# Dilated attention issued by pairs of heads from the first pair on, and turnings of probability blocks moved inside weight chunks

## The chip, the cores and the metric

The kernel runs on the 8 cores of one Trainium2 chip, one launch, no traffic between the cores. Core c owns 128 of the 1024 tokens: half of the sequence and one of four residues. The metric is the device time of the slowest core in microseconds (us), the median of several runs.

## The reference, cut to what matters

One decoder layer on x (1024 tokens, width 1024), all in float32:

```
h = RMSNorm(x);  q/k/v of 3 dilated groups, q/k/v of the sliding window, 2 gate pre-activations = h @ W_in
A = dilated attention: groups (window, dilation) = (128,1), (512,4), (2048,16), 8 heads, mixed by softmax_g(lse_g)
B = sliding-window attention (128), 8 query heads, 2 key heads, learned sinks
x += (sigmoid(gA) * (A @ W_a) + sigmoid(gB) * (B @ W_b)) @ W_out
x += CrossAttn(RMSNorm(x), RMSNorm(mem))        (4 heads, 256 memory tokens)
x += relu(RMSNorm(x) @ W1)^2 @ W2
out = RMSNorm(x)
```

## The kernel before

**Weights.** All weights are 85 chunks of 1 MB, in the order of use (`V1, K1, KVS, QS, QD, K2, K3, V2, V3, GATE, KX, BRANCH, ...`). Each chunk c is loaded by SyncE into a raw slot, copied by ScalarE to a float32r high part (`split_hi`, two copies of 128x1024) and reduced by VectorE to a low part (`split_lo`, two subtractions). TensorE multiplies high by high, high by low and low by high. The ring of split chunks holds three (`W_RING`): `split_hi(c)` waits until TensorE is through with chunk c-3.

**Order of the work.** Nothing is scheduled by a planner: each engine's instructions stand in the order in which the code of that engine is written, and semaphores tie them. ScalarE and VectorE each have one list, so what is written behind an instruction that waits does not start before it.

**One 512-column product.** `half_panel` runs half of the 1024 rows of the weights against one block of tokens: 4 steps of two products with the high part, then 4 products with the low part, 12 matmuls of 128x512. `pair_chunk` (K2, K3, V2, V3) runs it twice, for the block of past tokens and for the core's own; `own_chunk` (gate chunks) once. `between` puts other work in front of step `at`.

**Turnings.** A block that must stand the other way round is turned by TensorE into bank 5 or 6 (4 products of 128x128 with the identity), which alternate through the list `TURNS`. `turn(name)` waits until ScalarE has copied out the turning two places earlier (`tr_act`), and, where that one is split into high and low, until VectorE has subtracted (`tr_lo`). The list around the change reads k2_0, k2_1, sw1, sw2, k3_0, k3_1, sw3, m0a, m0b, m1a, m1b, d0A, d0B, d1A, d1B, d2A ...: k2 and k3 are rotated keys, sw the sliding-window probabilities of query block j, m the normed memory tokens, dN the dilated probabilities of head N (A four squares, B two).

**Sliding window, query block j.** `swa_scores(j)` on TensorE, `swa_max(j)` on VectorE, `swa_exp(j)` on ScalarE, `swa_norm(j)` on VectorE, `swa_turn(j)` on TensorE, `swa_turned(j)` (the copy into pT) on ScalarE, `swa_weighted(j)` on TensorE. ScalarE's list at the change is: copies of k2_0 and k2_1, `swa_turned(1)`, `swa_exp(2)`, `split_hi(K3 + 3)`, `swa_turned(2)`, `swa_exp(3)`, `split_hi(V2 + 2)`, copies of k3_0 and k3_1, `swa_turned(3)`. VectorE's is: `swa_max(2)`, `swa_norm(2)`, `split_lo(K3 + 3)`, rotation of k3_0 and of k3_1, `swa_max(3)`, `swa_norm(3)`.

**Dilated heads, beside the 8 gate chunks (21 to 28).** For head u the same steps are `dil_scores`, `dil_max`, `dil_exp`, `dil_norm`, `dil_turn`, `dil_turned`; `dil_weighted` takes a pair. Scores need 64 of the array's 128 rows: an even head uses the first 64, an odd one the others. Heads 2 to 7 have their scores issued by pairs, heads 0 and 1 singly. `mem_parts(i)` copies (ScalarE) and subtracts (VectorE) the turnings m0 or m1. `gate_add` reads bank 0 after two gate chunks; the next gate chunk waits for it (`gate_read`).

Of the kernel before, what the change touches and what calls it, by code (L numbers as in the profile page):

```python
# [54 lines left out]
PAIRS = 4  # L55
# [91 lines left out]
def hybrid_block(nc, x_turned, x_own, mem, pos, weights, g_mix, g_mem, g_cross, g_mlp, g_final, gate_bias, sink_rows,  # L147
                 dil_mask, swa_mask, freq, identity, out):
    ctx = ExitStack()
    with ctx:  # L150
# [214 lines left out]
        def _(act):  # L365
# [174 lines left out]
            def dil_exp(u):  # L540
                act.wait_ge(dneg, u + 1)
                t = sp[:, u % 2, :]
                act.activation(t, t, ACT.Exp, bias=neg_d[:, u:u + 1], scale=SCALE,
                               accum_out=den_d[:, u:u + 1]).then_inc(dexp, 1)
# [8 lines left out]
            def mem_parts(i):  # L553
                for b in range(2):
                    turned_k(f"m{i}{'ab'[b]}", mem_hi, 4 * b, slice(i * P, i * P + P))

            for u in range(8):
                if u == 0:
                    mem_parts(0)
                    dil_exp(0)  # L560
                    mem_parts(1)
                split_hi(GATE + u + 2)
                if u and u % 2 == 0:
                    dil_exp(u)
                    dil_exp(u + 1)
                dil_turned(u)
                if u == 0:
                    dil_exp(1)

            def mem_key(i):  # L570
                act.wait_ge(w_used, KX[i] + 1)
# [149 lines left out]
        def _(dve):  # L721
# [14 lines left out]
            def split_lo(c, between=None):  # L736
                for b, cols in enumerate((slice(0, CW // 2), slice(CW // 2, CW))):
                    if b and between is not None:
                        between()
                    dve.wait_ge(w_hi, 2 * c + b + 1)  # L740
                    dve.tensor_tensor(w_lo_t[c % W_RING][:, cols], raw[RAW_SLOT[c]][:, cols],  # L741
                                      w_hi_t[c % W_RING][:, cols].bitcast(F32), ALU.subtract).then_inc(w_lo_v, 1)
# [217 lines left out]

            def dil_max(u):

                dve.wait_ge(ds_done, u + 1 if u < 2 else u // 2 + 2)

                dve.wait_ge(tr_done, TURN[f"d{u - 2}B" if u >= 2 else "sw3"] + 1)
                for b, (n, w0, w) in enumerate(((0, 0, 2 * WIN), (1, 2 * WIN, WIN))):
                    src = bank[DIL_BANKS[u % 2][b]]
                    dve.tensor_tensor_reduce(sp[:, u % 2, w0:w0 + w], src[:, 0:w], dmask[:, w0:w0 + w], 1.0, LOWEST, ALU.add,
                                             ALU.max, mx_d[:, u, n:n + 1]).then_inc(dmax, 1)
                dve.wait_ge(dmax, 2 * u + 2)  # L970
                dve.tensor_scalar(neg_d[:, u:u + 1], mx_d[:, u, 0:1], mx_d[:, u, 1:2], -SCALE, ALU.max, ALU.mult)\
                    .then_inc(dneg, 1)

            def dil_norm(u):

                dve.wait_ge(dexp, u + 1)
                chain(dve.reciprocal(den_d[:, u:u + 1], den_d[:, u:u + 1]))
                dve.tensor_scalar(sp[:, u % 2, :], sp[:, u % 2, :], den_d[:, u:u + 1], None, ALU.mult).then_inc(dnorm, 1)

            def mem_parts(i):  # L980
                for b in range(2):
                    turned_low_k(f"m{i}{'ab'[b]}", mem_lo, mem_hi, 4 * b, slice(i * P, i * P + P))

            def gate_add(u):

                n = u // 2
                dve.wait_ge(w_used, GATE + u + 1)
                dve.wait_ge(bias_in, 16)
                g = gates[:, n * NCOL:n * NCOL + NCOL]
                dve.scalar_tensor_tensor(out=g, in0=bank[0][:, :], scalar=rs[:, OWN:OWN + 1], in1=g, op0=ALU.mult,  # L990
                                         op1=ALU.add).then_inc(gate_read, 1)

            dil_max(0)
            mem_parts(0)
            dil_norm(0)
            mem_parts(1)
            dil_max(1)
            split_lo(GATE + 2, lambda: dil_norm(1))
            gate_add(1)
            split_lo(GATE + 3)  # L1000
            for u in range(1, 8):
                if u > 1:
# [140 lines left out]
        def _(pe):  # L1143
# [157 lines left out]
                    near_key(t + 3)  # L1301


            def own_chunk(c, dst, part):
                half_panel(c, dst, own_hi, own_lo, part).then_inc(w_used, 1)

            def rotated(name, turn_no):
                pe.wait_ge(rot_done, ROPE[name] + 1)
# [22 lines left out]
            rotated("q1", 7)  # L1331


            def pair_chunk(c, banks, part, free=None, signal=False):
                for b, (hi, lo) in enumerate(((past_hi, past_lo), (own_hi, own_lo))):
                    if free is not None:
                        pe.wait_ge(*free[b])
                    ins = half_panel(c, bank[banks[b]][:, :], hi, lo, part)
                    if part and b == 0:
                        ins.then_inc(acc_done, 1)  # L1340
                ins.then_inc(w_used, 1)
# [36 lines left out]
            rotated("k2_1", 10)  # L1378
            swa_scores(2)
            swa_weighted(0)  # L1380
            swa_turn(1)
            pair_chunk(K3 + 1, (0, 1), 1)
            swa_scores(3)
            swa_turn(2)
            swa_weighted(1)
# [13 lines left out]

            def dil_scores(heads):  # L1400

                if heads[0] < 2:

                    pe.wait_ge(*((smax, 8), (v_out, 14))[heads[0]])
                    pe.wait_ge(tr_act, TURN["k3_1"] + 1)
                else:

                    pe.wait_ge(dmax, 2 * heads[0])
                pair = heads[0] // 2
                for g, keys in enumerate((k2T, k3T)):  # L1410
                    for u in heads:
                        r = rows_of(u)
                        pe.matmul(bank[DIL_BANKS[u % 2][0]][:, g * WIN:g * WIN + WIN], qT[r, 4 * (g + 1) + pair, :],
                                  keys[r, pair, :], start=True, stop=True)

                for u in heads:
                    r = rows_of(u)
                    for j in range(4):
                        ins = pe.matmul(bank[DIL_BANKS[u % 2][1]][32 * j:32 * j + 32, 0:WIN], qT[r, pair, 32 * j:32 * j + 32],
                                        k1T[r, pair, j * P:j * P + WIN], start=True, stop=True)  # L1420
                ins.then_inc(ds_done, 1)
# [26 lines left out]
                                        pT[:, u % 2, base:base + last - first], start=False, stop=t == NEAR - 1)  # L1448
                ins.then_inc(dpv, 1)

            dil_scores([0])
            for b in range(2):
                norm_turn(f"m0{'ab'[b]}", xn[0], b, XN_M[0])
            for u in range(2 * PAIRS):
                if u == 0:
                    pe.wait_ge(v_out, 12)
                elif u % 2 == 0:
                    pe.wait_ge(gate_read, u // 2)
                own_chunk(GATE + u, bank[0][:, :], u % 2)
                if u == 0:  # L1460
                    for b in range(2):
                        norm_turn(f"m1{'ab'[b]}", xn[1], b, XN_M[1])
                    dil_scores([1])
                elif u % 2 == 0:
                    dil_weighted(u // 2 - 1)
                dil_turn(u)
                if u % 2 and u < 7:
                    dil_scores([u + 1, u + 2])


            def mem_free(n):
# [287 lines left out]
```

## Time and profile before

| | |
|---|---|
| median of 3 runs | 408.02 us (407.83 to 408.65) |
| profiled execution, slowest core (core 5) | 408.98 us, span 407.2 us |
| spans of the 8 cores | 405.0 to 407.2 us |
| TensorE, VectorE, ScalarE busy | 397.0, 312.6, 271.6 us |
| weights and inputs read | 97.74 MB, 241 GB/s over the span |

The span runs from the first to the last instruction of the core. A matmul's recorded duration reaches into the next one's, so that what a matmul costs in a row is read from the distance of starts, not from its duration. All times below are microseconds from the span's start on core 5.

### The profile page before, as it was taken

The page shows a single profiled execution, that of the slowest core. Times are in us where ns is not written, and L with a number is a line of the kernel's source. Part 1 is how long each engine was busy: PE and PEld are TensorE (multiplying, and loading weights), DVE is VectorE, ACT ScalarE, POOL GpSimd, SP SyncE. Part 2 cuts the span into 40 slices and gives each one's busy share as a digit, 9 for nine tenths or more (in the row PEclk, how much of TensorE's full clock was granted, in tenths as well). Part 3 has the DMA queues.
Part 4 walks back from the last instruction along what each step waited for, and adds up shares of the span by engine and source line. Part 5 has one row for each costly group of instructions (what it writes and reads, how often), then busy time and mean ns, then how long its engine had stood idle before and what let it go on. Part 6 is the DMA issues. An engine that isn't in the chain of part 4 may idle for free.

```text
span 407.2 us, 5856 instructions; the slowest of 8 cores (405.0 to 407.2 us)
## 1 busy us (share of the span) xinstructions
PE 397.0 (97%) x2293; PEld 332.3 (82%) x2293; DVE 312.6 (77%) x445; ACT 271.6 (67%) x366; POOL 3.2 (1%) x7
## 2 busy tenths in 40 slices
PE   7999999999999999999999999999999999999993
PEld 3888888988877777777799898989988888888773
DVE  1798867469987847799863889874379988897886
ACT  3783714267656494977792857886569988876872
POOL 0020000000000000000000000000000000000000
PEclk9999999999999999999999999999999999999998
DMA  7999340069995825766579999988548999999931
GB/s 190 336 303 331 117 139 0 2 185 301 296 274 202 293 103 205 208 208 207 208 238 319 343 335 311 310 312 262 170 154 303 307 330 331 344 336 334 344 147 52
DMA packets 17051, 98.64 MB, mean 242 GB/s; under 512 B 2304, under 2 KB 3584, under 8 KB 6144
## 3 DMA queue, kind: packets, MB, share of 16 engines
q1 hardware_dynamic: 16592, 97.55, 73.2%
q10 hardware_dynamic: 432, 0.73, 0.5%
q8 instruction: 18, 0.29, 0.3%
q14 instruction: 9, 0.07, 0.1%
HBM read 97.74 MB, written 0.52 MB: 241 GB/s over the span
## 4 chain that ended last, share of the span: by engine, by line
PE 75%; DVE 10%; DMA 9%; ACT 3%; issue 1%; SPq 0%; DVEq 0%; ACTq 0%
PE bank L1193 12%; PE bank L1200 12%; PE bank L1195 10%; DMA raw<-in_weights 9%; DVE w_lo L741 6%; PE bank L1161 5%; PE bank L1176 5%; PE bank L1177 5%; PE bank L1180 5%; PE bank L1487 2%; PE bank L1489 2%; PE bank L1488 2%; PE bank L1206 2%; PE bank L1239 2%; PE bank L1242 2%; PE bank L1245 2%
## 5 line engine op out<-in xcount | busy, mean ns | idle before, releaser
L741 DVE TENSOR_TENSOR w_lo<-raw,w_hi 128x1024 fp32r<-128x1024 f32 x168 | 197.2, 1221 | 42.4 <-ACT w_hi L381 41.0
L381 ACT ACTIVATE w_hi<-raw 128x1024 fp32r<-128x1024 f32 x168 | 167.9, 1053 | 36.6 <-DMA raw<-in_weights 12.2
L1193 PE MATMUL bank<-w_hi,own_hi 128*128 128x512 f32 x208 | 79.7, 401 | 0.0
L1195 PE MATMUL bank<-w_hi,own_lo 128*128 128x512 f32 x176 | 68.8, 391 | 0.0
L1200 PE MATMUL bank<-w_lo,own_hi 128*128 128x512 f32 x208 | 55.8, 390 | 0.0
L1200 PEld LDWEIGHTS bank<-w_lo,own_hi 128*128 128x128 f32 x208 | 39.0, 188 | 8.3
L1193 PEld LDWEIGHTS bank<-w_hi,own_hi 128*128 128x128 f32 x208 | 38.9, 188 | 8.5 <-issue 1.2
L1195 PEld LDWEIGHTS bank<-w_hi,own_lo 128*128 128x128 f32 x176 | 33.1, 188 | 6.3
L1176 PE MATMUL bank<-w_hi,mem_hi 128*128 128x256 f32 x64 | 18.5, 289 | 0.0
L1487 PE MATMUL bank<-mem_hi,w_hi 128*128 128x256 f32 x64 | 18.4, 287 | 0.0
L869 DVE TENSOR_TENSOR rope_a<-bank,cos_t 128x512 f32<-128x512 f32 (+1 forms) x18 | 10.4, 577 | 10.3 <-PE bank L1180 7.0
L1177 PE MATMUL bank<-w_lo,mem_hi 128*128 128x256 f32 x64 | 18.1, 283 | 0.0
L1489 PE MATMUL bank<-mem_hi,w_lo 128*128 128x256 f32 x64 | 18.1, 283 | 0.0
L1180 PE MATMUL bank<-w_hi,mem_lo 128*128 128x256 f32 x64 | 18.1, 283 | 0.0
L1488 PE MATMUL bank<-mem_lo,w_hi 128*128 128x256 f32 x64 | 18.1, 283 | 0.0
L1633 PE MATMUL bank<-w_hi,hT_hi 128*128 128x512 f32 (+1 forms) x68 | 17.5, 380 | 0.4 <-ACT hT_hi L391 0.4
L1638 PE MATMUL bank<-w_hi,hT_lo 128*128 128x512 f32 (+1 forms) x68 | 17.5, 378 | 0.3 <-DVE hT_lo L789 0.3
L1642 PE MATMUL bank<-w_lo,hT_hi 128*128 128x512 f32 (+1 forms) x68 | 17.3, 377 | 0.0
L391 ACT ACTIVATE pT<-bank 128x512 f32<-128x512 f32 (+1 forms) x20 | 9.4, 514 | 10.7 <-PE bank L1161 10.7
L1193 PE MATMUL bank<-w_hi,act_hi 128*128 128x512 f32 x40 | 15.8, 394 | 0.0
L1176 PE MATMUL bank<-w_hi,act_hi 128*128 128x256 f32 (+1 forms) x50 | 15.7, 313 | 0.0
L1195 PE MATMUL bank<-w_hi,act_lo 128*128 128x512 f32 x40 | 15.6, 390 | 0.0
(210 smaller groups left out, 684.2 us busy)
## 6 DMA issues: line engine op xcount, KB each, us to landing
raw<-in_weights SPq DMA_DIRECT2D x84, 1024.0 KB, 9.8
x_feat<-in_x_turned SPq DMA_DIRECT2D x8, 320.0 KB, 10.7
gates<-in_gate_bias SPq DMA_DIRECT2D x1, 1024.0 KB, 9.9
raw<-in_weights SPq DMA_DIRECT2D x1, 768.0 KB, 9.0
past_raw<-in_x_turned SPq DMA_DIRECT2D x1, 512.0 KB, 14.2
gain<-in_g_mem SPq DMA_DIRECT2D x1, 512.0 KB, 11.3
gain<-in_g_cross SPq DMA_DIRECT2D x1, 512.0 KB, 13.8
mem_tile<-in_mem SPq DMA_DIRECT2D x1, 512.0 KB, 15.4
```

The costliest lines, as they stand in the source:

```text
L381: act.activation(w_hi_t[c % W_RING][:, cols], raw[RAW_SLOT[c]][:, cols], ACT.Copy).then_inc(w_hi, 1)
L741: dve.tensor_tensor(w_lo_t[c % W_RING][:, cols], raw[RAW_SLOT[c]][:, cols], w_hi_t[c % W_RING][:, cols].bitcast(F32), ALU.subtract).then_i ...
L1161: ins = pe.transpose(b[:, n * P:n * P + P], src, ident[:, :])
L1176: pe.matmul(dst, hi, whi, start=first, stop=False)
L1177: pe.matmul(dst, hi, wlo, start=False, stop=False)
L1180: return pe.matmul(dst, lo, whi, start=False, stop=last)
L1193: pe.matmul(dst, hi[:, 4 * part + k, :], whi, start=part == 0 and k == 0, stop=False)
L1195: pe.matmul(dst, lo[:, 4 * part + k, :], whi, start=False, stop=False)
L1200: ins = pe.matmul(dst, hi[:, 4 * part + k, :], rows(c, k)[1], start=False, stop=low_ready is None and part == 1 and k == 3)
L1487: pe.matmul(dst, whi[:, cols], mem_hi[:, k, :], start=k == 0, stop=False)
L1488: pe.matmul(dst, whi[:, cols], mem_lo[:, k, :], start=False, stop=False)
L1489: ins = pe.matmul(dst, wlo[:, cols], mem_hi[:, k, :], start=False, stop=k == KD - 1)
```

## The change

Five things are written differently. (1) `swa_turn(1)` no longer stands ahead of chunk K3+1 but between the two blocks of that chunk. (2) The scores of heads 0 and 1 are one `dil_scores([0, 1])`, put behind the first step of gate chunk 21, and wait for what both needed. (3) On VectorE `mem_parts(0)` comes ahead of `dil_max(0)`, and `mem_parts(1)` behind `dil_norm(1)`; on ScalarE `dil_exp(1)` comes ahead of `mem_parts(1)`. (4) The turning of each even head stands behind the first step of the next gate chunk instead of ahead of it. (5) The first `gate_add` stands inside `split_lo(GATE + 2)` instead of behind it. Waits and counts follow; the matmuls of the weights stay as they are.

```diff
--- before.py
+++ after.py
@@ ScalarE @@
                 if u == 0:
                     mem_parts(0)
                     dil_exp(0)
+                    dil_exp(1)
                     mem_parts(1)
                 split_hi(GATE + u + 2)
...
                 dil_turned(u)
-                if u == 0:
-                    dil_exp(1)
@@ VectorE @@
             def dil_max(u):
 
-                dve.wait_ge(ds_done, u + 1 if u < 2 else u // 2 + 2)
+                dve.wait_ge(ds_done, u // 2 + 1)
...
+            mem_parts(0)
             dil_max(0)
-            mem_parts(0)
+            dil_max(1)
             dil_norm(0)
+            dil_norm(1)
             mem_parts(1)
-            dil_max(1)
-            split_lo(GATE + 2, lambda: dil_norm(1))
-            gate_add(1)
+            split_lo(GATE + 2, lambda: gate_add(1))
             split_lo(GATE + 3)
@@ TensorE @@
-            def own_chunk(c, dst, part):
-                half_panel(c, dst, own_hi, own_lo, part).then_inc(w_used, 1)
+            def own_chunk(c, dst, part, between=None):
+                half_panel(c, dst, own_hi, own_lo, part, between, 1).then_inc(w_used, 1)
...
-            def pair_chunk(c, banks, part, free=None, signal=False):
+            def pair_chunk(c, banks, part, free=None, between=None):
                 for b, (hi, lo) in enumerate(((past_hi, past_lo), (own_hi, own_lo))):
+                    if b and between is not None:
+                        between()
...
             swa_weighted(0)
-            swa_turn(1)
-            pair_chunk(K3 + 1, (0, 1), 1)
+            pair_chunk(K3 + 1, (0, 1), 1, between=lambda: swa_turn(1))
             swa_scores(3)
...
-                if heads[0] < 2:
-
-                    pe.wait_ge(*((smax, 8), (v_out, 14))[heads[0]])
+                if heads[0] == 0:
+
+                    pe.wait_ge(smax, 8)
+                    pe.wait_ge(v_out, 14)
                     pe.wait_ge(tr_act, TURN["k3_1"] + 1)
...
-            dil_scores([0])
             for b in range(2):
                 norm_turn(f"m0{'ab'[b]}", xn[0], b, XN_M[0])
-            for u in range(2 * PAIRS):
+            for u in range(0, 2 * PAIRS, 2):
                 if u == 0:
                     pe.wait_ge(v_out, 12)
-                elif u % 2 == 0:
+                else:
                     pe.wait_ge(gate_read, u // 2)
-                own_chunk(GATE + u, bank[0][:, :], u % 2)
+                own_chunk(GATE + u, bank[0][:, :], 0, (lambda: dil_scores([0, 1])) if u == 0 else None)
                 if u == 0:
                     for b in range(2):
                         norm_turn(f"m1{'ab'[b]}", xn[1], b, XN_M[1])
-                    dil_scores([1])
-                elif u % 2 == 0:
+                else:
                     dil_weighted(u // 2 - 1)
-                dil_turn(u)
-                if u % 2 and u < 7:
-                    dil_scores([u + 1, u + 2])
+                own_chunk(GATE + u + 1, bank[0][:, :], 1, lambda: dil_turn(u))
+                dil_turn(u + 1)
+                if u < 6:
+                    dil_scores([u + 2, u + 3])
```

The first place is TensorE's order around chunk K3+1, where `ident,sp` into bank5 is the turning sw1. Before, it stands between the weighted sums of query block 0 (`pT,vs`) and the block of past tokens:

```order
L1352 MATMUL bank4<-ksT,qsT 128x256 [waits smax]
L1352 MATMUL bank7<-ksT,qsT 128x256
L1365 MATMUL bank3<-pT,vs 64x128 [waits tr_act]
L1365 MATMUL bank3<-pT,vs 64x128 x3
L1161 MATMUL bank5<-ident,sp 128x128 [waits tr_act,snorm]
L1161 MATMUL bank5<-ident,sp 128x128 x3
L1193 MATMUL bank0<-w_hi1,past_hi 128x512 [waits w_hi]
L1195 MATMUL bank0<-w_hi1,past_lo 128x512
```

In the changed kernel it stands behind the last product of the past block, and ahead of the own block:

```order
L1199 MATMUL bank0<-w_lo1,past_hi 128x512 [waits w_lo_v]
L1199 MATMUL bank0<-w_lo1,past_hi 128x512
L1199 MATMUL bank0<-w_lo1,past_hi 128x512 [waits w_lo_v]
L1199 MATMUL bank0<-w_lo1,past_hi 128x512
L1160 MATMUL bank5<-ident,sp 128x128 [waits tr_act,snorm]
L1160 MATMUL bank5<-ident,sp 128x128 x3
L1192 MATMUL bank1<-w_hi1,own_hi 128x512 [waits w_hi]
L1194 MATMUL bank1<-w_hi1,own_lo 128x512
```

The second place is VectorE's order at the start of the dilated heads, where `mem_lo` is the subtraction of a memory turning, `sp,mx_d` the maximum over a head's scores and `sp<-sp,den_d` its norm. Before:

```order
L741 TENSOR_TENSOR w_lo1<-raw1,w_hi1 128x1024 [waits w_hi] x2
L968 ISA sp,mx_d<-bank4,dmask 128x512 [waits tr_done,ds_done]
L968 ISA mx_d 128x1
L968 ISA sp,mx_d<-bank7,dmask 128x256
L968 ISA mx_d 128x1
L971 TENSOR_SCALAR neg_d<-mx_d 128x1 [waits dmax]
L789 TENSOR_TENSOR mem_lo<-bank6,mem_hi 128x4x128 [waits tr_act]
L789 TENSOR_TENSOR mem_lo<-bank5,mem_hi 128x4x128 [waits tr_act]
L977 RECIPROCAL den_d<-den_d 128x1 [waits dexp]
L978 TENSOR_SCALAR sp<-sp,den_d 128x768 [waits dv]
L789 TENSOR_TENSOR mem_lo<-bank6,mem_hi 128x4x128 [waits tr_act]
L789 TENSOR_TENSOR mem_lo<-bank5,mem_hi 128x4x128 [waits tr_act]
```

In the changed kernel the subtractions of m1 (the second pair of `mem_lo`) stand behind the norms of both heads:

```order
L970 TENSOR_SCALAR neg_d<-mx_d 128x1 [waits dmax]
L967 ISA sp,mx_d<-bank1,dmask 128x512 [waits tr_done,ds_done]
L967 ISA mx_d 128x1
L967 ISA sp,mx_d<-bank2,dmask 128x256
L967 ISA mx_d 128x1
L970 TENSOR_SCALAR neg_d<-mx_d 128x1 [waits dmax]
L976 RECIPROCAL den_d<-den_d 128x1 [waits dexp]
L977 TENSOR_SCALAR sp<-sp,den_d 128x768 [waits dv]
L976 RECIPROCAL den_d<-den_d 128x1 [waits dexp]
L977 TENSOR_SCALAR sp<-sp,den_d 128x768 [waits dv]
L788 TENSOR_TENSOR mem_lo<-bank6,mem_hi 128x4x128 [waits tr_act]
L788 TENSOR_TENSOR mem_lo<-bank5,mem_hi 128x4x128 [waits tr_act]
```

The third place is TensorE's order at the start of gate chunk 22, behind the turnings of m1 (`ident,xn_both`) and with head 0's turning as `ident,sp`. Before, scores of head 1 come first, then the turning, then the chunk:

```order
L1413 MATMUL bank1<-k2T,qT 128x256 [waits tr_act,v_out]
L1413 MATMUL bank1<-k3T,qT 128x256
L1419 MATMUL bank2<-k1T,qT 32x256 x4
L1161 MATMUL bank6<-ident,sp 128x128 [waits tr_lo,tr_act,dnorm]
L1161 MATMUL bank6<-ident,sp 128x128 x3
L1161 MATMUL bank5<-ident,sp 128x128 [waits tr_lo,tr_act]
L1161 MATMUL bank5<-ident,sp 128x128
L1193 MATMUL bank0<-w_hi1,own_hi 128x512 [waits w_hi]
```

In the changed kernel one step of the chunk stands ahead of the turning, and the scores of head 1 are gone from here:

```order
L1160 MATMUL bank5<-ident,xn_both 128x128 [waits tr_lo,tr_act,xn_done]
L1160 MATMUL bank5<-ident,xn_both 128x128 x3
L1192 MATMUL bank0<-w_hi1,own_hi 128x512 [waits w_hi]
L1194 MATMUL bank0<-w_hi1,own_lo 128x512
L1160 MATMUL bank6<-ident,sp 128x128 [waits tr_lo,tr_act,dnorm]
L1160 MATMUL bank6<-ident,sp 128x128 x3
L1160 MATMUL bank5<-ident,sp 128x128 [waits tr_lo,tr_act]
L1160 MATMUL bank5<-ident,sp 128x128
```

Both ways the first turning of head 0 waits for `tr_lo`, the subtraction of m1a.

## Rows read from the trace of the kernel before

**Rows 1.** The page's first part: TensorE's busy time, share, instructions

```profile
PE 397.0 (97%) x2293; PEld 332.3 (82%) x2293; DVE 312.6 (77%) x445; ACT 271.6 (67%) x366; POOL 3.2 (1%) x7
```

**Rows 2.** The waits of TensorE over the span: total, times, longest

```profile
PE bank L1161 <- ACT k2T L391: 0.6, 1, 0.6
```

**Rows 3.** Timeline, TensorE, chunks K3+1 to V3+1: start, duration, what, [idle before]

```profile
127.21 0.66 PE L1365 MATMUL bank<-pT,vs 128*64 128x128 f32 x8
128.51 0.63 PE L1161 MATMUL bank<-ident,sp 128*128 128x128 f32 x4 [0.64 <-ACT k2T L391]
...
131.74 0.39 PE L1193 MATMUL bank<-w_hi,own_hi 128*128 128x512 f32 x1
...
134.55 0.70 PE L1352 MATMUL bank<-ksT,qsT 64*128 64x256 f32 x4
...
142.94 0.66 PE L1365 MATMUL bank<-pT,vs 128*64 128x128 f32 x8
143.53 0.66 PE L1161 MATMUL bank<-ident,sp 128*128 128x128 f32 x4
...
149.59 0.66 PE L1365 MATMUL bank<-pT,vs 128*64 128x128 f32 x8
...
153.07 0.39 PE L1193 MATMUL bank<-w_hi,own_hi 128*128 128x512 f32 x1
...
155.79 0.39 PE L1193 MATMUL bank<-w_hi,past_hi 128*128 128x512 f32 x1
```

**Rows 4.** Timeline, ScalarE, 127 to 144: copies of turnings and exponentials

```profile
127.79 1.05 ACT L391 ACTIVATE k2T<-bank 128x512 f32<-128x512 f32 x2
129.17 0.60 ACT L391 ACTIVATE pT<-bank 128x512 f32<-128x512 f32 x1 [0.32 <-PE bank L1161]
130.33 0.51 ACT L494 ACTIVATE sp<-sp,neg_s 128x257 f32<-128x257 f32 x1 [0.56 <-DVE neg_s L916]
...
139.82 0.51 ACT L494 ACTIVATE sp<-sp,neg_s 128x257 f32<-128x257 f32 x1 [3.29 <-DVE neg_s L916]
...
142.72 1.05 ACT L391 ACTIVATE k3T<-bank 128x512 f32<-128x512 f32 x2
```

**Rows 5.** Windows, VectorE alone: stretch, length, busy (instructions), clock, DMA

```profile
131.46:139.80 8.34, 7.95 (x17) 1.00 0.97 306
```

**Rows 6.** Timeline, TensorE, 161 to 176: scores of heads 0, 1, then 2 and 3

```profile
161.32 0.70 PE L1413 MATMUL bank<-k2T,qT 64*128 64x256 f32 x2
...
162.95 1.09 PE L1161 MATMUL bank<-ident,xn_both 128*128 128x128 f32 x8
163.80 0.48 PE L1193 MATMUL bank<-w_hi,own_hi 128*128 128x512 f32 x1
...
167.59 0.70 PE L1413 MATMUL bank<-k2T,qT 64*128 64x256 f32 x2
...
169.22 0.88 PE L1161 MATMUL bank<-ident,sp 128*128 128x128 f32 x6
...
173.63 0.70 PE L1413 MATMUL bank<-k2T,qT 64*128 64x256 f32 x4
...
175.29 0.50 PE L1193 MATMUL bank<-w_hi,own_hi 128*128 128x512 f32 x1
```

**Rows 7.** Timeline, VectorE: first maximum, subtraction of m1, a pair's maxima and norms

```profile
163.08 0.69 DVE L968 CUSTOM_DVE_ANT_0 sp<-bank,dmask 128x512 f32<-128x512 f32 x1 [2.53 <-PE bank L1419]
...
167.90 1.29 DVE L789 TENSOR_TENSOR mem_lo<-bank,mem_hi 128x512 fp32r<-128x512 f32 x2
...
176.75 0.69 DVE L968 CUSTOM_DVE_ANT_0 sp<-bank,dmask 128x512 f32<-128x512 f32 x1
...
180.53 0.62 DVE L978 TENSOR_SCALAR sp<-sp,den_d 128x768 f32<-128x768 f32 x1
```

**Rows 8.** Windows, all engines: length, PE, PEld, DVE, ACT, POOL busy, clock, DMA

```profile
285.00:295.00 10.00, 10.00 (x88) 10.00 (x87) 3.63 (x4) 5.13 (x8) 0.00 (x0) 1.00 0.49 163
...
330.00:360.00 30.00, 30.00 (x140) 24.84 (x139) 26.27 (x25) 25.00 (x30) 0.00 (x0) 1.00 1.00 335
```

## The prediction

> **What bounds the kernel now.** I read the page's first part first. TensorE is busy 397.0 of 407.2 us [rows 1], so nothing is to be won unless TensorE's own list grows shorter, and any wait put into it counts in full. The list of TensorE's waits comes next, to see what is left: behind the first weights there is one wait worth the name, 0.6 us, a turning that waits for ScalarE's copy k2T [rows 2]. Then I read the timelines of TensorE, ScalarE and VectorE side by side at the two places that the change touches, 127 to 156 us and 161 to 181 us. The reader is to see there, on TensorE, the distances between starts; on the other two, which instruction stands behind which, and how long each was ready before TensorE asked for it. The order on each engine is known from the code; all that is to be found is where it now waits.
>
> **A price list from starts.** Half a chunk between products of the same kind takes 155.79 - 153.07 = 2.72. Eight products of weighted sums and a half chunk behind them take 153.07 - 149.59 = 3.48, so some 0.17 more than the sums' 0.59 (143.53 - 142.94) and 2.72. A turning of four squares and a half chunk take 131.74 - 128.51 = 3.23, so the turning is 0.51 and coming into and out of it costs nothing that shows. Half a chunk ahead of scores, which use 64 rows of the array, takes 134.55 - 131.74 = 2.81, 0.09 more [rows 3].
>
> **Part one: sw1 inside K3+1.** TensorE first. Before, weighted sums 0 start at 127.21, end about 127.8, and the turning waits for the copy of k2_0 until 128.51. In the new order the past block follows at once: 127.21 + 3.48 = 130.69 is the start of sw1, and scores 3 come at 130.69 + 0.51 + 2.81 = 134.01 instead of 134.55 [rows 3]. Gain so far: 0.54.
>
> Now what is queued behind it. ScalarE's copy of sw1 started 0.66 after the turning (129.17 against 128.51) and `swa_exp(2)` stands behind it. The exponential was held not by the copy but by VectorE's negated maximum, and started at 130.33 [rows 3, 4]. With sw1 at 130.69 the copy starts at 131.35, and it occupies the engine for about 0.5 (1.05 for two copies): `swa_exp(2)` starts at about 131.9, 1.55 late. What depends on it has no slack. VectorE's `swa_norm(2)`, `split_lo(K3 + 3)`, the rotations of k3_0 and k3_1 and `swa_max(3)` run from 131.46 to 139.8 with 7.95 of 8.34 busy [rows 5], and at their end ScalarE had waited 3.29 for VectorE before `swa_exp(3)` at 139.82. Behind that stand `split_hi(V2 + 2)` and the copy of k3_0 at 142.72, with no idle noted ahead of it [rows 4]. All of it moves by 1.55: the copy of k3_0 starts at 144.27.
>
> The turning sw3 needs that copy, since it goes into the same bank 5. From the copy of k2_0 to the turning that waited for it were 128.51 - 127.79 = 0.72, so sw3 starts at about 144.99. Before it stood at 143.53, and the copy it needed was good for 142.72 + 0.72 = 143.44: it just fitted [rows 3, 4]. So the wait that is removed (0.54 net) comes back as one of 144.99 - (143.53 - 0.54) = 2.0, and TensorE is 1.46 later than before. The bounds: if only the other thing that sw3 waits for (the norm of block 3) were late, the loss would be less than 0.5, and if the moved work cost VectorE and ScalarE nothing, 0.54 would be won; on the other side I allow 0.3 more, the sum of a tenth at each of the three engines' hand-overs. I take +1.46, since each link is a row.
>
> A rule of the skill bears on this: the Trainium skill (TensorE: Matmul & The Clock Gate, section "Architectural detail: the array is 16× 32×32, not 1× 128×128") says that ScalarE and VectorE take their instructions strictly in order. The rows agree: the exponential never passed a waiting copy. Were it otherwise, `swa_exp(2)` would stay at 130.33 and this part would come out 0.54 faster.
>
> **Part two: the start of the gate chunks.** Scores of one head take 162.95 - 161.32 = 1.63 and 169.22 - 167.59 = 1.63; scores of two heads 175.29 - 173.63 = 1.66, as the heads use different rows of the array [rows 6]. One block is saved: -1.6. The block now stands inside a chunk, which costs 0.09 in and about 0.1 out; as much is saved at the old places. In the clock of before, with part one left out: m0 is turned from 161.23, chunk 21 starts 0.85 later (163.80 - 162.95) at 162.1, the first step (two products) ends at 162.6, the scores start at 162.7, last to 164.4, the rest of the chunk to 166.8, m1 is turned until 167.6, the first step of chunk 22 ends at 168.2. There the turning of head 0 stands.
>
> What is late for it: not its norm but its bank. d0A goes into the bank of m1a and needs VectorE's subtraction of m1a, which now stands behind both heads' maxima and norms. The first maximum starts 163.08 - 161.32 = 1.76 after the scores, at 164.5. From there to the end of the second norm a pair took 180.53 + 0.62 - 176.75 = 4.4: 168.9. Two subtractions took 1.29, so m1a is done at 169.5 and m1b at 170.2 [rows 6, 7]. TensorE waits at d0A from 168.2 to 169.5, and d0B a tenth more: +1.4. Bounds: ScalarE's high copies of m1, which stand behind both exponentials, are done sooner than VectorE comes to them; if VectorE did the pair in less, the wait is 1.0; nothing makes it vanish short of another order. In the order before, the subtractions ended at 167.90 + 1.29 = 169.19 and the turning began at 169.22: they just fitted [rows 6, 7].
>
> **Part three: the even heads' turnings.** Per later pair, weighted sums now lead into weights instead of into a turning. That costs what the price list gave, 0.17 at most [rows 3], and 0 at least; a turning inside a chunk is as dear as one ahead of it. I take 0.1 each, three pairs, +0.3. What it could win is a wait for a norm; the rows show none that the list of waits counts [rows 2]. Moving `gate_add(1)` costs VectorE a wait of about half a us for the end of chunk 22, hidden by TensorE's scores of heads 2 and 3; without that cover chunk 23 would begin that much later.
>
> **Sum.** -0.54 + 2.0 - 1.6 + 1.4 + 0.3 = +1.56, say +1.5. No DMA is issued in another place. Does it reach the end? Loads are the bound late (share 1.00 at 330 to 360 us), but from 285 to 295 they run at half (0.49), since the slots are full and wait for TensorE's pace; all that comes behind starts later by the same amount [rows 8]. The profiled execution took 408.98 us (span 407.2), 0.96 above the median of 408.02; 408.98 + 1.5 is 410.5, and the median becomes 409.5, 0.37% slower. A measurement of this kernel can tell about 0.2%, 0.8 us.
>
> **The rivals.**
> - *Both new waits stay away.* Then -0.54 - 1.6 + 0.3 = -1.8, 406.2 us. It needs 1.5 us of slack in a chain that showed 0.1 (143.44 against 143.53), and VectorE at m1a 1.3 earlier. If both waits together are 0.8 less than forecast, the result can't be told from none any more; if they are 2.4 less, it is faster by more than 0.2%. 0.08.
> - *Only sw3's wait stays away*, because the rotations or the split have slack that the busy share hides: -0.54 - 1.6 + 1.4 + 0.3 = -0.4, 407.6 us. For it: 0.39 of 8.34 is idle [rows 5]; against: that is a quarter of what is needed. 0.09.
> - *Only the bank of m1a is free in time*: 1.56 - 1.4 = +0.2, 408.2 us. 0.05.
> - *The late stage takes up the delay*, as loads bound it: 408.0 to 408.5 us. For it: share 1.00; against: the half-idle stretch ahead [rows 8]. 0.05.
> - *The clock falls after a wait.* The granted clock is 1.00, the upper level of 2.4 GHz, in all windows shown [rows 8], also around the wait of 0.64; after a wait of 2.0 at 143 us it could fall to 1.2 GHz, where a half chunk of 2.72 would take twice that. One such half chunk is +2.7, 412.2 us. The Trainium skill (TensorE: Matmul & The Clock Gate, section "Why this matters for your kernels") says the clock drops after longer idleness between bursts. 0.05.
> - *The forecast itself*, +1.0 to +2.1: 409.0 to 410.1 us. 0.68.
>
> **How the numbers follow.** The likeliest is 409.5. Leaving out the first two of the rivals and the falling clock (0.22, less what of the second lies above 407.7) leaves 0.8 between 407.7 and 410.3. Slower by over 0.2%: 0.68 + 0.05, less 0.02 for a forecast that falls short: 0.71. Within 0.2%: 0.09 + 0.05 + 0.05 and that 0.02: 0.21. Faster: 0.08.
>
> **What would show it.** In the profile after: TensorE's list of waits no longer has L1161 for k2T (0.6) but for k3T, about 2 us, at 143 us; `swa_exp(2)` about 1.5 later and the idle ahead of it ended by the copy; a wait of L1161 for `mem_lo` of VectorE, about 1.3 us at 169.6 us; one block of scores less (the second of 1.63); scores 3 half a us earlier. The prediction is wrong if sw3 starts before 144 us, or if d0A waits less than half a us.

## The result, and the profile after

| | before | changed |
|---|---|---|
| median of 6 runs | 407.98 us (407.83 to 408.65) | 410.56 us (410.17 to 410.94) |
| profiled execution, slowest core | 408.98 us, span 407.2 us (core 5) | 410.94 us, span 409.1 us (core 0) |
| spans of the 8 cores | 405.0 to 407.2 us | 406.4 to 409.1 us |

The changed kernel takes 1.006 times as long (95% interval 1.0048 to 1.0072): 2.6 us slower. Slower was forecast, but by 1.5 us, and 410.56 lies above the range of 407.7 to 410.3. Medians are over all executions, while ratios, core spans and counts leave out those in which one die ran longer at a lower clock; of the first four experiments, where every kernel, that of before too (437.08 us), ran at a granted clock near 0.9, only the waits are read.

The page's first part gives no hint, as half a us more of TensorE's busy time is all that differs from [rows 1]:

```profile
PE 397.5 (97%) x2293; PEld 332.9 (81%) x2293; DVE 312.4 (76%) x445; ACT 271.4 (66%) x366; POOL 3.0 (1%) x7
```

TensorE's waits in the changed kernel, core 0 (total, times, longest), behind the first weights, against the single one of [rows 2]:

```profile
PE bank L1160 <- ACT k3T L391: 1.9, 1, 1.9
PE bank L1160 <- DVE mem_lo L788: 1.4, 1, 1.4
PE bank L1638 <- DVE hT_lo L788: 0.2, 1, 0.2
```

The wait for k2T is gone, and the two that were forecast stand in its place, at their forecast sizes (2.0 and 1.4). So the surplus is not in a wait. TensorE's timeline on core 5 of the changed kernel answers to [rows 3] and [rows 6]:

```profile
126.85 0.70 PE L1353 MATMUL bank<-ksT,qsT 64*128 64x256 f32 x4
127.48 0.66 PE L1366 MATMUL bank<-pT,vs 128*64 128x128 f32 x8
...
130.94 0.60 PE L1160 MATMUL bank<-ident,sp 128*128 128x128 f32 x4
...
134.22 0.70 PE L1353 MATMUL bank<-ksT,qsT 64*128 64x256 f32 x4
...
145.15 0.63 PE L1160 MATMUL bank<-ident,sp 128*128 128x128 f32 x4 [1.88 <-ACT k3T L391]
...
171.26 1.01 PE L1160 MATMUL bank<-ident,sp 128*128 128x128 f32 x6 [1.41 <-DVE mem_lo L788]
...
175.17 0.70 PE L1414 MATMUL bank<-k2T,qT 64*128 64x256 f32 x4
...
196.19 0.70 PE L1414 MATMUL bank<-k2T,qT 64*128 64x256 f32 x4
```

Two more lines of before, core 5, belong beside them: the scores of query block 2, and those of heads 6 and 7.

```profile
126.58 0.70 PE L1352 MATMUL bank<-ksT,qsT 64*128 64x256 f32 x4
...
194.64 0.70 PE L1413 MATMUL bank<-k2T,qT 64*128 64x256 f32 x4
```

To compare executions, distances are taken, not starts. From the weighted sums to sw3 are 145.15 - 127.48 = 17.67 against 143.53 - 127.21 = 16.32 before, +1.35. From sw3 to the scores of heads 2 and 3 are 175.17 - 145.15 = 30.02 against 173.63 - 143.53 = 30.10, -0.08. Together 1.27 us. The forecast for this stretch was 1.46 - 1.6 + 1.4 = 1.26; the 0.3 of part three was to come behind it.

ScalarE on the same core shows how the delay travelled. Columns as in [rows 4]:

```profile
131.57 0.60 ACT L391 ACTIVATE pT<-bank 128x512 f32<-128x512 f32 x1 [2.45 <-PE bank L1160]
132.06 0.50 ACT L494 ACTIVATE sp<-sp,neg_s 128x257 f32<-128x257 f32 x1
...
141.54 0.51 ACT L494 ACTIVATE sp<-sp,neg_s 128x257 f32<-128x257 f32 x1 [5.34 <-DVE neg_s L915]
...
142.54 1.99 ACT L381 ACTIVATE w_hi<-raw 128x1024 fp32r<-128x1024 f32 x2
144.44 0.57 ACT L391 ACTIVATE k3T<-bank 128x512 f32<-128x512 f32 x1
```

The copy of sw1 now waits for its turning, with `swa_exp(2)` behind it and no idle in between. From TensorE's weighted sums to that exponential are 132.06 - 127.48 = 4.58, against 130.33 - 127.21 = 3.12 before, so it is 1.46 late. At 141.54 ScalarE again waits for VectorE, which was busy 7.93 of 8.32 us in the stretch that answers to [rows 5]:

```profile
133.20:141.52 8.32, 7.93 (x17) 1.00 0.92 281
```

The copy of k3_0 is as late: 144.44 - 127.48 = 16.96 behind the weighted sums, against 142.72 - 127.21 = 15.51.

Up to here everything is as forecast. Next come the spans of the cores (three of eight) with their mean granted clock:

```profile
core 0: 409.1 us, clock 0.990
...
core 2: 408.3 us, clock 0.991
...
core 4: 406.6 us, clock 0.995
```

and TensorE in the window from 144 to 149 us of all cores, here cores 0 and 5 (length, PE busy, clock, DMA share, GB/s):

```profile
144.00:149.00 5.00, 4.40 (x15) 0.66 0.46 164
...
144.00:149.00 5.00, 3.85 (x19) 1.00 0.12 33
```

Here is the rest. Around and behind the wait of 1.9 the granted clock of cores 0 and 2 is 0.66 in this stretch, and 1.00 in the other six. In single windows of core 0:

```profile
143.00:146.00 3.00, 1.40 (x7) 0.85 0.00 0
146.00:147.00 1.00, 1.00 (x4) 0.50 0.55 82
147.00:148.00 1.00, 1.00 (x3) 0.50 0.79 328
148.00:149.00 1.00, 1.00 (x5) 0.74 0.97 410
149.00:150.00 1.00, 1.00 (x6) 1.00 0.55 229
```

It is the lower of the two levels, 0.50 (1.2 GHz), from just past 145 to past 148 us, though TensorE is busy throughout: the clock fell after the wait had ended (at 144.60). TensorE's timeline of core 0 shows the products starting further apart:

```profile
144.60 0.63 PE L1160 MATMUL bank<-ident,sp 128*128 128x128 f32 x4 [1.89 <-ACT k3T L391]
144.99 0.67 PE L1192 MATMUL bank<-w_hi,past_hi 128*128 128x512 f32 x1
145.46 0.63 PE L1194 MATMUL bank<-w_hi,past_lo 128*128 128x512 f32 x1
...
149.41 0.39 PE L1192 MATMUL bank<-w_hi,own_hi 128*128 128x512 f32 x1
```

and of core 5, where the clock stays at 1.00:

```profile
145.53 0.47 PE L1192 MATMUL bank<-w_hi,past_hi 128*128 128x512 f32 x1
145.85 0.39 PE L1194 MATMUL bank<-w_hi,past_lo 128*128 128x512 f32 x1
...
148.38 0.39 PE L1192 MATMUL bank<-w_hi,own_hi 128*128 128x512 f32 x1
```

From sw3 to the own block are 149.41 - 144.60 = 4.81 on core 0 and 148.38 - 145.15 = 3.23 on core 5: the low clock costs 1.6 us there.

The chain of work that ended last (core 0) goes through the same place:

```profile
141.40 0.68 ACT sp L494 x3
142.09 1.89 ACT w_hi L381 x2
143.98 0.49 ACT k3T L391
...
144.60 0.63 PE bank L1160 x4
```

### The profile page after: what moved, and what is told of

Read it like the earlier page. It is cut to its first block, busy times and chain, and to the rows that moved or that the text cites. A ratio compares the mean times of both kernels' runs of the same rounds, so it can differ in the third digit from the quotient of the medians.

```text
span 409.1 us, 5855 instructions; the slowest of 8 cores (406.4 to 409.1 us)
## 1 busy us (share of the span) xinstructions
PE 397.5 (97%) x2293; PEld 332.9 (81%) x2293; DVE 312.4 (76%) x445; ACT 271.4 (66%) x366; POOL 3.0 (1%) x7
## 4 chain that ended last, share of the span: by engine, by line
PE 83%; DVE 6%; DMA 6%; ACT 3%; issue 1%; SPq 0%; DVEq 0%; ACTq 0%
PE bank L1192 15%; PE bank L1199 14%; PE bank L1194 12%; DMA raw<-in_weights 6%; PE bank L1160 5%; PE bank L1175 5%; PE bank L1176 4%; PE bank L1179 4%; DVE w_lo L740 3%; PE bank L1487 2%; PE bank L1488 2%; PE bank L1489 2%; PE bank L1205 2%; PE bank L1638 2%; PE bank L1642 2%; PE bank L1633 2%
```

## The experiments

Two theories stood against each other. **Waits alone**: the new waits cost 1.4 us per core, nothing else does, and the rest is chance in which core is slowest. **Waits and clock**: the waits cost 1.4 us, and the falling clock behind the wait of 1.9 adds more than a us in some cores, of which the slowest sets the time. A third puts the loss beyond 1.5 us down to the heads' part, and there is the prediction's rival that the late stage absorbs delays. The recorded expectations use letters, and use them anew for each run: their "Theory A" is waits and clock, or the part of it that the run tests (the delay goes through ScalarE's order), and "Theory B" or "Rival" is what stands against it there.

Since the time is that of the slowest core, the table has the mean span of single cores as well, those of before from the same chip. A core is called fallen where its mean granted clock is 0.993 or less (n: cores counted). Where TensorE's windows show the place of the fall, in the profiled executions of the changed kernel (twice) and of sw1 moved alone, these are exactly the cores whose clock fell around sw3: 2, 3 and 1 of 8. In the other executions only the mean clock is known. Of the cores of before none of 352 has fallen on the two chips of most rows, and one of 112 on the third (both mended again, k3 copies first).

| kernel | ratio to before (95%) | mean core span, not fallen (n) | fallen (n) | before |
|---|---|---|---|---|
| changed, again | 1.0054 (1.0040 to 1.0067) | 406.74 (25) | 407.92 (15) | 405.34 |
| sw1 moved alone | 1.0050 (1.0031 to 1.0068) | 406.93 (24) | 408.25 (24) | 405.55 |
| heads' part alone | 0.9991 (0.9982 to 1.0000) | 405.32 (80) | none | 405.34 |
| changed, wait filled | 1.0034 (1.0020 to 1.0048) | 406.93 (80) | none | 405.55 |
| sw1's copy last | 0.9998 (0.9987 to 1.0010) | 405.50 (96) | none | 405.55 |
| heads, m1 earlier | 0.9970 (0.9958 to 0.9983) | 404.17 (56) | none | 405.34 |
| both mended | 0.9966 (0.9953 to 0.9979) | 404.23 (72) | none | 405.55 |
| both mended, again | 0.9968 (0.9956 to 0.9980) | 405.37 (40) | none | 406.66 |
| even turnings ahead | 0.9979 (0.9969 to 0.9988) | 404.50 (88) | none | 405.34 |
| k3 copies first | 0.9962 (0.9950 to 0.9974) | 404.66 (71) | 407.9 (1) | 406.66 |

### sw1 alone, heads alone

The kernel before with only the move of sw1, run twice:

```diff
-            swa_turn(1)
-            pair_chunk(K3 + 1, (0, 1), 1)
+            pair_chunk(K3 + 1, (0, 1), 1, between=lambda: swa_turn(1))
```

> The kernel before with one edit: sw1 turned between the two blocks of chunk K3+1; nothing of the heads' part. Theory A (the wait moves to sw3, and in some cores the clock then falls for a while): TensorE waits about 1.9 us at sw3 for the copy of k3_0, each core is 1.4 us later, cores whose clock falls another 1.6, so the slowest of 8 is 2.4 to 2.8 us above before: about 410.6. Theory B (the loss beyond 1.5 us comes from the heads' part): 409.4, and all cores at a granted clock of 0.995 or more.

> The kernel with sw1 moved alone, once more, on another chip, since all runs of the first comparison, those of the kernel before too, fell on a chip with a mean granted clock near 0.9. Theory A: wait of 1.9 us at sw3, cores whose clock falls behind it, slowest core 2.4 to 2.8 us above before. Theory B: 1.4 us, no core whose clock falls.

The changed kernel with that move undone, run twice:

```diff
-            pair_chunk(K3 + 1, (0, 1), 1, between=lambda: swa_turn(1))
+            swa_turn(1)
+            pair_chunk(K3 + 1, (0, 1), 1)
```

> The changed kernel with sw1 turned ahead of chunk K3+1 again, as before; the heads' part stays. Theory A: the wait of 0.6 us for k2_0 is back, none at sw3, 1.4 us at d0A for the subtraction of m1a with the clock at its upper level behind it; -1.6 for the block of scores, +1.4 for the wait, +0.2 for the rest: within 0.3 us of before, 408.0. Theory B: 409 to 410, with cores at a granted clock below 0.993.

> The changed kernel with sw1 turned as before, once more, since its first comparison fell on a chip at a granted clock of 0.9. Theory A: a wait of 1.4 us at d0A, not long enough for the clock to fall in any core; -1.6 + 1.4 + 0.2: within 0.3 us of before. Rival (any wait over a us lets the clock fall): cores below 0.993 behind 169 us, 1 us or more slower.

In the first run of each (441.09 and 436.97 us, 437.08 before) sw1 alone kept the wait for k3T of 1.9 and the heads' part that for mem_lo of 1.4. In its second run sw1 alone takes 410.74 against 408.94 of before: 1.8 us. That is less than the 2.4 to 2.8 expected, and its interval (1.3 to 2.8 us) does not tell 1.4 from 2.6; the fallen cores, 24 of 48, do. TensorE's wait on its core 2:

```profile
PE bank L1161 <- ACT k3T L391: 1.9, 1, 1.9
```

and TensorE's window from 143 to 150 us on core 1 and then on core 2, which has fallen:

```profile
143.00:150.00 7.00, 5.12 (x27) 1.00 0.32 110
...
143.00:150.00 7.00, 5.17 (x18) 0.76 0.44 133
```

The heads' part alone is no change (407.71 against 408.28): its wait of 1.4 is paid for by the saved block of scores. Core 0 of that kernel:

```profile
PE bank L1160 <- DVE mem_lo L788: 1.4, 1, 1.4
...
PE bank L1160 <- ACT k2T L391: 0.6, 1, 0.6
```

Per core the parts add up: 406.93 - 405.55 = 1.38 and 405.32 - 405.34 = -0.02 make 1.36, where the whole change has 406.74 - 405.34 = 1.40. The fallen cores carry another 1.2 (407.92 - 406.74) to 1.3 (408.25 - 406.93).

### The exponential ahead of the copy

sw1 moved, and on ScalarE:

```diff
+            swa_exp(2)
             swa_turned(1)
-            swa_exp(2)
             split_hi(K3 + 3)
```

> The first kernel (sw1 inside K3+1, heads as before), and on ScalarE the exponentials of query block 2 ahead of the copy of sw1 instead of behind it. Theory A (the delay runs through the order on ScalarE): no wait at sw3 and no clock below the upper level; 0.5 us faster than before, 407.5. Rival (the turning itself inside the chunk is dear, or sw3 is late for another reason): still 1 us or more slower than before.

The wait for k3T went from 1.9 to 0.9, not away as expected (438.17 us against 437.08; this kernel was not run again at full clock, so its time settles nothing). The timelines of ScalarE and VectorE on core 5:

```profile
139.23 0.60 ACT L391 ACTIVATE pT<-bank 128x512 f32<-128x512 f32 x1 [0.56 <-PE bank L1161]
139.73 2.00 ACT L381 ACTIVATE w_hi<-raw 128x1024 fp32r<-128x1024 f32 x2
...
140.81 2.36 DVE L741 TENSOR_TENSOR w_lo<-raw,w_hi 128x1024 fp32r<-128x1024 f32 x2 [1.29 <-ACT w_hi L381]
```

The copy, still waiting for its turning, now holds up `split_hi(K3 + 3)` instead, and VectorE, the engine without slack, waits 1.29 for that.

### sw1's copy behind the split too

```diff
-            swa_turned(1)
             swa_exp(2)
             split_hi(K3 + 3)
+            swa_turned(1)
```

> The kernel before with sw1 between the blocks of K3+1, and on ScalarE the copy of sw1 behind both the exponentials of query block 2 and the split of chunk K3+3. With the exponentials alone ahead there was still a wait of 0.9 us at sw3, since the split behind the copy came late for VectorE. Theory A (the delay runs through ScalarE's order, and the split is its second half): no wait at sw3, 0.5 us faster than before. Rival (sw3 is late for another reason): a wait of 0.9 us or more stays, and no gain.

ScalarE's copy of k3_0 and TensorE's sw3 (core 3):

```profile
142.85 1.05 ACT L391 ACTIVATE k3T<-bank 128x512 f32<-128x512 f32 x2
...
143.57 0.63 PE L1161 MATMUL bank<-ident,sp 128*128 128x128 f32 x4 [0.44 <-ACT k3T L391]
```

Both stand where they stood before (142.72 and 143.53, [rows 3, 4]). The delay is gone from the chain, so it had come through the copy's place in ScalarE's list. But nothing is won either, where 0.5 us had been expected: TensorE is half a us earlier and waits 0.4 for a copy that is not. Moving the turning only moved the wait. No core of 96 has fallen.

### The wait kept, but filled

The changed kernel with eight products between the weighted sums and sw3 whose result is read by nobody:

```diff
             swa_weighted(2)
+            pe.wait_ge(smax, 8)
+            for n in range(8):
+                pe.matmul(bank[7][:, :], own_hi[:, 0, :], rows(V2, 0)[0], start=True, stop=True)
             swa_turn(3)
```

> The changed kernel, and ahead of sw3 eight products of 128x512 whose result nobody reads, some 1.8 us of work that lies inside the wait of 1.9 us. Theory A (part of the loss is the clock that falls after a wait in which the array stands still): sw3 starts at the same time, the granted clock stays at the upper level in all cores, and the slowest core gains 0.8 to 1.3 us against the changed kernel: 409.2 to 409.7. Rival (the clock falls for another reason, or its fall doesn't set the time): as the changed kernel, 410.4 to 410.8.

> The changed kernel with eight products that nobody reads inside the wait at sw3, once more. Theory A: the clock stays at its upper level in all cores, 1.4 us above before. Rival (the fall of the clock does not set the time): 2.6 us above before.

The first run took 439.47 us against 437.08. TensorE's timeline on core 0 of the second:

```profile
142.52 2.11 PE L1392 MATMUL bank<-w_hi,own_hi 128*128 128x512 f32 x8
144.48 0.63 PE L1160 MATMUL bank<-ident,sp 128*128 128x128 f32 x4
```

and its window there from 144 to 149 us:

```profile
144.00:149.00 5.00, 5.00 (x25) 1.00 0.45 108
```

sw3 comes no sooner (144.48; 144.60 on core 0 of the changed kernel), so the chain is as late as ever, and the unfallen core's span is the same: 406.93, as with sw1 moved alone. What is gone is the clock's fall: none of 80 cores, against 24 of 48 with sw1 moved alone on the same chip (the changed kernel itself was not run on it). The time is 1.2 us over before (410.16 against 408.94), near the 1.4 of the waits alone, instead of the 1.8 of sw1 moved alone. By waits alone no core's clock should have depended on the filling, so the counts part the theories: the idle array, not the lateness of sw3, lets the clock fall. How much the fall costs in the median is less sure, 0.6 us by these two kernels, whose intervals overlap.

### The changed kernel again

> The changed kernel itself, beside the others on one chip. Theory A: a core whose clock does not fall is 1.3 to 1.5 us above a core of before, one whose clock falls behind sw3 another 1.3, and in each execution at least one core of eight is of that kind; slowest core 2 to 2.7 us above before. Rival (the excess over 1.4 is chance of the first chip): 1.4 us.

15 of 40 cores fell (17 of 48 in the first measurement). The median is 410.32 against 408.28, 2.0 us above before instead of the 2.6 of the first measurement.

### m1 earlier

The changed kernel with sw1 where it was; the parts of m1 ahead of head 1's exponential and norm, and m1 turned inside chunk 21, ahead of its last step (`memory_turn` stands for its two turnings), so that its subtraction comes sooner:

```diff
                     dil_exp(0)
-                    dil_exp(1)
                     mem_parts(1)
+                    dil_exp(1)
...
             dil_norm(0)
-            dil_norm(1)
             mem_parts(1)
+            dil_norm(1)
...
-                own_chunk(GATE + u, bank[0][:, :], 0, (lambda: dil_scores([0, 1])) if u == 0 else None)
+                own_chunk(GATE + u, bank[0][:, :], 0, {1: lambda: dil_scores([0, 1]), 3: memory_turn} if u == 0 else None)
```

> As the one before, with m1 turned inside gate chunk 21 and its copies and subtractions between the two heads' steps. Theory A: wait at d0A 0.2 us instead of 1.4, so 1.2 us faster than before. Rival (the block of scores saves nothing inside a chunk, or the late stage eats the gain): within 0.5 us of before.

The turning of head 0 on core 0:

```profile
168.50 1.01 PE L1160 MATMUL bank<-ident,sp 128*128 128x128 f32 x6 [0.24 <-DVE mem_lo L788]
```

1.2 us of the wait are gone and 405.34 - 404.17 = 1.17 of the core span; the ratio is 0.9970. What is won at 169 us is still there at the end, although loads bound the stage at 330 to 360 us [rows 8]: the rival that this stage absorbs it fell.

### Everything mended, and what is left

Both mendings in the changed kernel (sw1's copy behind the split, m1 earlier), run twice:

> The changed kernel with three things in another order: ScalarE's copy of sw1 behind the exponentials of block 2 and the split of K3+3; m1 turned inside gate chunk 21, behind its third step; its high copies between the exponentials of heads 0 and 1, and its subtractions between their norms. Theory A (the loss is the two waits and the clock, and the changed order is sound without them): wait at d0A 0.3 us, none at sw3, -0.5 - 1.6 + 0.3 + 0.3: 1.5 us faster than before, 406.5. Rival (turnings inside chunks are dear in themselves): 0.5 us faster at most.

> The mended kernel again, as the partner of the one before on the same chip: 1.2 to 1.4 us faster than the kernel before, with waits of 0.4 us at sw3 and 0.2 us at d0A.

Where no wait at sw3 and 1.5 us had been expected, it keeps a wait for k3T of 0.4 and one for mem_lo of 0.2, and takes 407.52 us against 408.94, then 408.66 against 409.90. Over the kernel with the heads alone mended it gains next to nothing (-1.32 and -1.17 per core, on two chips), as the run with sw1's copy last had it. Two kernels more start from it. The even heads' turnings ahead of their chunks:

```diff
+                if u:
+                    dil_turn(u)
-                own_chunk(GATE + u + 1, bank[0][:, :], 1, lambda: dil_turn(u))
+                own_chunk(GATE + u + 1, bank[0][:, :], 1, None if u else lambda: dil_turn(u))
```

> The mended kernel (copy of sw1 last, m1 early), with the turnings of heads 2, 4 and 6 ahead of the next gate chunk, as in the kernel before; head 0's stays inside. By the price of 0.1 each for leading weighted sums into weights: 0.3 us faster than the mended kernel, less what a wait for the norm of head 2 takes (0 to 0.5). Rival (the turnings' place inside hides such a wait at every pair): slower than the mended kernel by 0.2 or more.

A wait comes back, here on core 6:

```profile
PE bank L1160 <- DVE sp L977: 0.5, 1, 0.5
```

and the cores take 0.5 longer than with the turnings inside (0.84 instead of 1.32 below before, each against its own chip). The rival was right: the place inside the chunk covers a wait for head 2's norm. And the copies of k3_0 and k3_1 ahead of the split:

```diff
+            for b in range(2):
+                turned_k(f"k3_{b}", k3T, 0, slice(b * P, b * P + P))
             split_hi(V2 + 2)
-            for b in range(2):
-                turned_k(f"k3_{b}", k3T, 0, slice(b * P, b * P + P))
```

> The mended kernel, and on ScalarE the copies of k3_0 and k3_1 ahead of the split of chunk V2+2 instead of behind it. Theory A (what is left of sw1's move is the 0.4 us wait for the copy of k3_0, since TensorE comes to sw3 0.5 us earlier while ScalarE comes to the copy as before): no wait at sw3, each core 0.4 us faster than in the mended kernel, 1.7 us faster than before. Rival (sw3 then waits for the norm of block 3, or the split that now comes later makes a new wait): the same as the mended kernel within 0.2 us.

On core 0 ScalarE and TensorE read:

```profile
142.51 1.09 ACT L391 ACTIVATE k3T<-bank 128x512 f32<-128x512 f32 x2 [1.10 <-PE bank L1160]
...
143.43 0.66 PE L1160 MATMUL bank<-ident,sp 128*128 128x128 f32 x4
```

The copy now waits for its turning (1.10 idle) instead of standing behind a split, and sw3 starts without idle. 408.24 us against 409.90, and 404.66 per core against the 405.37 of the kernel it starts from: 0.7, where the removed wait was 0.4. In the medians this step is not told from none (0.9962 and 0.9968, intervals overlapping), but against the kernel before the whole is 0.4% faster, the best ratio measured.

## Why the prediction was right in direction and wrong in size

- **Part one, right up to its price per core.** The gain ahead of scores 3 was 0.54 by forecast; the distance from scores 2 went from 134.55 - 126.58 = 7.97 on core 5 of before to 134.22 - 126.85 = 7.37: 0.6. `swa_exp(2)` was to be 1.55 late and was 1.46, and the copy of k3_0 behind it 1.45. The wait of 2.0 was 1.9, the loss of 1.46 is 1.35 by distances and 1.38 in the mean core span of sw1 alone. The exponential did not pass the waiting copy (2.45 idle ahead of the copy, none ahead of the exponential), and the run with the copy behind the split confirms the link by removing it. By the rule of the Trainium skill that the prediction drew on (TensorE: Matmul & The Clock Gate, section "Architectural detail: the array is 16× 32×32, not 1× 128×128") it could not pass; the trace agrees.
- **Part two, right.** The wait at d0A was to be 1.4 and is 1.41. With one block of 1.6 saved this part comes to -0.08 by distances, forecast -0.2; parts two and three together come to -0.02 in the spans of the heads alone, forecast +0.1. That the bank and not the norm is late was shown by turning and subtracting m1 earlier.
- **Part three, its size too high.** Turnings inside later chunks were priced at +0.1 per pair. From heads 2 and 3 to heads 6 and 7 were 194.64 - 173.63 = 21.01 before and 196.19 - 175.17 = 21.02 after, two pairs: nothing. In the mended kernel, where the heads come earlier, the inside place was worth 0.5.
- **The rival in which the late stage absorbs the delay** (0.05) fell with the gain of 1.17 that reached the end.
- **The step that failed: the clock.** The sum took the granted clock as 1.00 in all eight cores after a wait of 2.0, with no term for its fall. As a rival the fall got 0.05, on the ground that the clock was 1.00 around the only wait to be seen, one of 0.64. The lines cited for that, [rows 8], lie at 285 to 295 and 330 to 360 us; the window around that wait stands below this list. A wait of 0.64 tells nothing of one three times as long. The runs show 56 of 136 cores fallen (15 of 40, 17 of 48, 24 of 48). A fall costs 1.6 us on the spot (4.81 against 3.23), less than the 2.7 that the rival priced, and 1.2 to 1.3 in the core's span. In all of the 17 executions behind those counts at least one core had fallen, and in 15 the slowest core was a fallen one. So the chance in one core was the wrong measure: in the time of the slowest core the fall was all but certain.
- **Part of the size is luck.** 1.4 for the waits and 1.2 for the fall make the 2.6 measured, but the same change came to 2.0 and sw1 alone to 1.8 later, so that the fall added 0.4 to 1.2 to the time of the slowest core. That is less than its 1.2 to 1.3 in one core, since among eight unfallen cores one is slow already: 406.4 in the mean, against 405.3 for all cores, in the kernel before beside the second measurement.
- **Idleness and the clock.** The Trainium skill (TensorE: Matmul & The Clock Gate, section "Why this matters for your kernels") is why the rival stood there at all; a fall to 0.50 of the clock behind idleness agrees with it. It speaks of longer gaps than the 1.9 us that did it here, and the measurement decides.

TensorE's window around the wait of 0.64 in the kernel before (core 5):

```profile
126.00:133.00 7.00, 6.36 (x40) 1.00 0.28 104
```

What stays open: why the clock falls in some cores and not in others of the same execution that wait equally long. Core 5 waited 1.88 and stayed at 1.00, core 0 waited 1.89 and fell.

## What to carry to other kernels

A turning that is moved takes with it everything that is queued behind its copy on an engine that works in order; move the copy in that list as well, behind what has no slack, or the wait only changes its place. Where the time is that of the slowest of eight cores, an event that befalls a core in two of five executions befalls some core in nearly every one, and the price is what the slowest core then loses, here a third of the event's own cost or more. And a new wait of nearly 2 us on TensorE is to be priced with the clock behind it, or kept filled with work.

## What the runs showed of the hardware

- The kernels with an unfilled wait of 1.9 us had 56 of 136 cores fallen, the heads alone with one of 1.4 us none of 80 (1.00 in all profiled cores from 165 to 175 us), and the kernel with eight products in the wait of 1.9 none of 80. On core 0 the clock came back by itself: 0.50 in the windows to 148 us, 0.74 to 149, 1.00 from there.
- Of the 1.6 us lost on the spot 1.2 to 1.3 show in the mean spans of the fallen cores; where the rest is made good was not followed.
